# Two-layer decoder on eight cores: weight casts into used slots, the sines of later tiles and one norm placed later

## The diff under test

In the first stage the angles of both groups are put at fixed places of the attention, the sines of tiles 1 to 4 and the load of tile 1's table behind the attention, and the sines of tiles 5 to 7 behind the next norm; the angles of that group now lie in xT[1], so the input of tile 1 waits until their sines are stored. A load into a used slot (cast or reload) is not issued before the last rope job of the first tile. In stage 1 the norm and the jobs of the next tile (the third) begin after 40 instead of 20 pieces of the gate stream.

```diff
--- before.py
+++ after.py
@@ -326,14 +326,10 @@
         attn = attention_stream(A) if A is not None else []
         if s == 0:
             p.put("lam", 0)
-            more = []
+            for g in range(1, (NT + 6) // 4):
+                attn[36 * g:36 * g] = [(0.01, lambda g=g: p.put("angle", g))]
             if NT > 1:
-                p.put("angle", 1)
-                more += [lambda: p.put("sine", 1), lambda: p.put("trig", 1)]
-            if NT > 5:
-                more.append(lambda: p.put("angle", 2))
-                attn.append((0.01, lambda: p.put("sine", 2)))
-            attn[36:36] = [(0.01, thing) for thing in more]
+                attn += [(0.01, lambda: p.put("sine", 1)), (0.01, lambda: p.put("trig", 1))]
         if B is not None:
 
             ns(B, "l1", 7, 7)
@@ -407,13 +403,15 @@
                 ns(A, "f0", o - 1, 4)
         ns(A, "f0", 7, 4)
         nf(A, "f0")
+        if s == 0 and NT > 5:
+            p.put("sine", 2)
         run(rest[8:])
         main = gate_stream(A, 0, (0, 1), (2, 3), 0, NHC)
         tail = down_stream(A, 0, (0, 1), 0, 8)
         nxt = A + 1 if A + 1 < NT else None
         if nxt is not None:
             load_x(nxt)
-            split = 20
+            split = 40 if s == 1 else 20
             run(only(main[:split]))
             side = []
             for c in range(10):
@@ -459,6 +457,7 @@
     p.keep_at = {}
     first = {}
     reached = [0, 0]
+    quiet = index["rot", 0, 0, 15] + 1
     for g in range(len(p.use_of)):
         again = p.use_of[g] in first
         if again:
@@ -473,7 +472,7 @@
         p.slot_of.append(z)
         p.held_by.append(holder[z])
         if holder[z] is not None:
-            reached[again] = max(reached[again], index[p.ends[holder[z]]] + 1)
+            reached[again] = max(reached[again], index[p.ends[holder[z]]] + 1, quiet)
         p.load_at.setdefault(reached[again], []).append(g)
         holder[z] = g
     p.room_users = [[g for g in range(len(p.use_of)) if p.slot_of[g] in range(NRING + 4 * v, NRING + 4 * v + 4)] for v in range(2)]
@@ -568,6 +567,8 @@
 
         if g == 0:
             return start_up[:, 1024 + 1024 * i:2048 + 1024 * i].bitcast(F32)
+        if g == 2:
+            return xT[1][:, i, :]
         return hF[:, 2 * i:2 * i + 2, :].rearrange("p a b -> p (a b)").bitcast(F32)
 
     def bank(b, c0=0, n=512):
@@ -1036,8 +1037,10 @@
                 q.wait_ge(rstd_made, at["rstd", ("nf", t, w)])
                 if w == "f0":
 
+                    if NT > 1:
+                        q.wait_ge(trig_kept[1], 32 * len(group_tiles(1)))
                     for g in range(1, (NT + 6) // 4):
-                        q.wait_ge(trig_kept[g], 32 * len(group_tiles(g)))
+                        q.wait_ge(trig_turn[g], 2)
                 eng.scalar_tensor_tensor(out=dst[:, c, :], in0=xT[t % 2][:, c, :], scalar=prm[:, gcol + c:gcol + c + 1],
                                          in1=rstd[slot["rstd", ("nf", t, w)]][:], op0=ALU.mult, op1=ALU.mult).then_inc(h_made)
             elif k == "ss":
@@ -1173,8 +1176,6 @@
         if g == 0:
             m = 0
         q.wait_ge(pos_in[g], 16 * len(group_tiles(g)))
-        if g == 2:
-            q.wait_ge(trig_kept[1], 32 * len(group_tiles(1)))
         eng.tensor_copy(out=base, in_=ints).then_inc(step)
         q.wait_ge(step, m + 1)
         eng.tensor_scalar(out=base, in0=base, scalar1=prm[:P4, P_INVF:P_INVF + 1], scalar2=float(1.0 / (2 * np.pi)),
@@ -1285,6 +1286,8 @@
                 c = it[2]
                 if t >= 2:
                     q.wait_ge(x_out[t % 2][c], 16 * (t // 2))
+                elif t == 1 and NT > 5:
+                    q.wait_ge(trig_kept[2], 32 * len(group_tiles(2)))
                 eng.dma_start(out=xT[t % 2][:, c, :], in_=dr_x[t][:, c, :]).then_inc(x_in[t % 2][c], 16)
             elif k == "angle" and t == 0:
                 for g in range(1, (NT + 6) // 4):
```

## What the kernel has to compute

```python
def rope_tables(positions):
    inv = 1.0 / (ROPE_THETA ** (jnp.arange(0, HEAD_DIM, 2, dtype=jnp.float32) / HEAD_DIM))
    ang = positions.astype(jnp.float32)[..., None] * inv
    return jnp.cos(ang), jnp.sin(ang)

def diff_attention(h, cos, sin, w_qkv, q_norm, k_norm, lam_p, subln, w_o, layer_idx):
    q, k, v = jnp.split(h @ w_qkv, [DA_QK, 2 * DA_QK], axis=-1)
    q = apply_rope(rms_norm(q.reshape(B, S, DA_HEADS, 2, HEAD_DIM), q_norm), cos, sin)
    k = apply_rope(rms_norm(k.reshape(B, S, DA_HEADS, 2, HEAD_DIM), k_norm), cos, sin)
    # per head: a = softmax(q0 k0) - lam * softmax(q1 k1), causal; o = rms_norm(a @ v, subln)
    return o.reshape(B, S, DA_V) @ w_o

def reference(x, positions, ...):
    for l in range(DEPTH):
        h = rms_norm(x, attn_norm[l])
        x = x + (diff_attention(h, ...) if l == 0 else swa_sink_attention(h, ..., *shared_kv(x, ...)))
        g, u = jnp.split(rms_norm(x, ffn_norm[l]) @ w_gate_up[l], 2, axis=-1)
        x = x + (jax.nn.silu(g) * u) @ w_down[l]
    return x
```

## The kernel as it stood

| what | before |
|---|---|
| time, median of 3 runs | 3958.59 us (3956.53 to 3986.97) |
| time of the profiled execution | 3952.15 us |
| its span, slowest core | 3950.6 us |
| spans of the 8 cores | 3934.6 to 3950.6 us |
| mean granted TensorE clock of the cores | 0.955 to 0.958 |
| TensorE busy | 3534.0 us (89%) |
| VectorE, ScalarE, GpSimd busy | 47%, 47%, 6% |
| moved by DMA | 477.41 MB, mean 121 GB/s |

### Profiler output for the unedited kernel

One profiled execution on the slowest core, in us unless ns is written; L12 is line 12 of the kernel. 1 busy time (PEld: TensorE's weight loads), 2 busy tenths in 40 slices (PEclk: granted clock), 3 DMA queues, 4 the chain that ended last, 5 costly groups with the idle time before them and its releaser, 6 DMA issues.

```text
span 3950.6 us, 62132 instructions; the slowest of 8 cores (3934.6 to 3950.6 us)
## 1 busy us (share of the span) xinstructions
PE 3534.0 (89%) x20336; PEld 1653.5 (42%) x20336; DVE 1873.8 (47%) x3719; ACT 1850.6 (47%) x2730; POOL 217.4 (6%) x256
## 2 busy tenths in 40 slices
PE   5599799897999979899899988999899997989979
PEld 2334344343444434444344444444344443444434
DVE  4555454553536533355453654556354563434442
ACT  4453543545535456544533544354554545554341
POOL 2401200000000000000100010000100001000000
PEclk9599999998999999999999999999899999999989
DMA  9289967431235312254235332353223431114414
GB/s 197 59 201 204 213 125 186 153 119 54 86 102 172 133 49 70 71 170 139 80 108 171 132 119 70 107 177 132 69 79 104 168 134 55 69 66 149 135 59 149
DMA packets 161517, 477.41 MB, mean 121 GB/s; under 512 B 17176, under 2 KB 17432, under 8 KB 161208
## 3 DMA queue, kind: packets, MB, share of 16 engines
q1 hardware_dynamic: 143560, 424.96, 32.1%
q0 software_dynamic: 17648, 48.47, 8.2%
HBM read 455.90 MB, written 65.93 MB: 132 GB/s over the span
## 4 chain that ended last, share of the span: by engine, by line
PE 70%; DVE 8%; DMA 7%; ACT 7%; issue 6%; SPq 1%; DVEq 0%; POOL 0%; ACTq 0%; POOLq 0%
PE ps L840 25%; PE ps L852 14%; PE ps L743 7%; PE ps L828 6%; PE ps L806 5%; PE ps L780 4%; ACT PT L971 3%; DMA wscr<-V 2%; PE ps L764 2%; PE ps L869 2%; DMA wscr<-ring 2%; DMA wscr<-KT 2%; PE ps L864 1%; ACT rstd L913 1%; PE ps L756 1%
## 5 line engine op out<-in xcount | busy, mean ns | idle before, releaser
L840 PE MATMUL ps<-hF,ring 128*128 128x512 bf16 x4976 | 1206.0, 382 | 22.5 <-DVE hF L1041 15.2
L971 ACT ACTIVATE PT<-ps 128x1024 bf16<-128x1024 f32 (+1 forms) x764 | 698.7, 915 | 678.7 <-PE ps L782 485.1
L840 PEld LDWEIGHTS ps<-hF,ring 128*128 128x128 bf16 x4976 | 459.7, 98 | 558.3 <-issue 94.2
L852 PE MATMUL ps<-arena,ring 128*128 128x512 bf16 x2585 | 589.0, 381 | 15.0 <-DVE xT L1077 12.6
L806 PE MATMUL ps<-V,PT 128*128 128x129 bf16 x4352 | 367.7, 226 | 18.7 <-DVE PT L1099 9.9
L852 PEld LDWEIGHTS ps<-arena,ring 128*128 128x128 bf16 x2585 | 249.4, 98 | 313.8 <-issue 27.9
L806 PEld LDWEIGHTS ps<-V,PT 128*128 128x128 bf16 x4352 | 287.8, 101 | 153.3 <-issue 78.1
L780 PE MATMUL ps<-q,KT 64*128 64x512 bf16 (+3 forms) x640 | 230.8, 361 | 108.3 <-ACT PT L971 107.8
L1095 DVE TENSOR_TENSOR arena<-ps,sg 128x512 bf16<-128x512 f32 x352 | 243.5, 692 | 113.0 <-PE ps L840 83.5
L1051 DVE SCALAR_TENSOR_TENSOR qnb<-ps,prm,rstd 128x512 bf16<-128x512 f32 x208 | 155.9, 749 | 280.6 <-ACT rstd L915 280.3
L939 ACT ACTIVATE sqb<-xT 128x512 bf16<-128x512 f32 x256 | 153.6, 622 | 247.5 <-DVE xT L1073 154.6
(11 more groups left out here) (145 smaller groups left out, 3945.5 us busy)
## 6 DMA issues: line engine op xcount, KB each, us to landing
ring<-wscr SPq DMA_DIRECT2D x461, 512.0 KB, 3.5
ring<-wscr SPq DMA_DIRECT2D x217, 352.0 KB, 3.5
xT<-x SPq DMA_DIRECT2D x64, 256.0 KB, 6.6
out<-xT SPq DMA_DIRECT2D x64, 256.0 KB, 4.6
ring<-w POOLq DMA_DIRECT2D x29, 512.0 KB, 13.5
wscr<-ring SPq DMA_DIRECT2D x29, 512.0 KB, 10.7
KT<-w POOLq DMA_DIRECT2D x22, 512.0 KB, 16.5
wscr<-KT SPq DMA_DIRECT2D x22, 512.0 KB, 12.7
```

The source lines that it names most:

```text
L840: last = eng.matmul(bank(p.bank[grp]), lhsT=slab(it, kc * 256 + colo, 128), rhs=hF[:, kc, :], start=(kc == 0), stop=(kc == 7))
L852: last = eng.matmul(bank(p.bank[grp]), lhsT=slab(it, (kc % 11) * 128, 128), rhs=arena[:, kc, :], start=(kc == 0), stop=(kc == NHC - 1))
L971: eng.activation(out=PT[slot["pt", it]][:].rearrange("p (c n) -> p c n", c=2)[:, :, 0:N], in_=ps[:, b * 512:(b + 2) * 512].rearrange("p (c ...
```

## A guess before measuring

TensorE was taken to bound the whole span, with the change acting mainly in the first 240 us, where it waits. Casts, sines and norm were summed to about 16 us, giving 3942 us, range 3925 to 3958 us.

## Measured

Change in run time: -0.3%.

| what | before | after |
|---|---|---|
| time, median of 20 runs each | 3963.34 us | 3954.2 us |
| ratio of the undisturbed runs | | 0.997 (95% interval 0.9959 to 0.9982) |
| time of the profiled execution | 3952.15 us | 3949.54 us |
| its span, slowest core | 3950.6 us (core 4) | 3948.0 us (core 6) |
| spans of the 8 cores | 3934.6 to 3950.6 us | 3925.8 to 3948.0 us |

The change makes the kernel 0.3% faster, about 12 us. After the change this mean is 3948.9 us.

What follows compares the result with a forecast made beforehand.

Steps and rivals of the forecast that it cites:

- the casts: First tile, first 240 us: casts into used slots moved behind the last q/k job, forecast to gain about 16 to 18 us.
- the sines: First attention: sines of tiles 1 to 4 leave it, 3 us gained; two sines behind the second norm, 2 to 3 us back.
- The third tile's norm: The norm of the third tile, begun later by the change, was put at 0 to 2 us.
- the terms as they were given: Casts 16 to 18 us, sines 3 us more, 2 to 3 us back, third tile's norm 0 to 2 us.
- the long one of 11.4 us: First tile: TensorE's longest of eleven waits for q/k, 25.2 us together; forecast to go entirely.
- a third to a half of them: First tile: share forecast to go of TensorE's other 13.8 us of q/k waits, since the job's own chain stays.
- the later stage, which is held by transfers: At 300 to 350 us, DMA share 0.89: begins when the output projection frees its slots, so should move forward with everything ahead.
- the price of the sines' new places: 3 us gained in the first attention (two sines of 0.61 us, likely two table loads); 2 to 3 us lost behind the second norm.
- the wait of the second tile's input: Behind the second norm: this input waits for two sines now standing there, forecast to cost 2 to 3 us.
- The way to the other side: Strongest counter-case: casts put off crowd behind the jobs, first gates get slabs late, transfer-bound stage starts with fewer slabs; 3970 us.
- The table load: First attention, ScalarE's chain: a load of 1.28 us, likely two, counted with two sines of 0.61 us in the 3 us gain.

## Afterwards

### Why the prediction was right, and where it was wrong

The time lies within the range: 3942 us was predicted with 3925 to 3958 us, and 3954.2 us was measured (ratio 0.997, 0.9959 to 0.9982), no change by 1% as forecast. The direction held, and the size was 16 us against some 12 us. That closeness is in part luck. (What follows is read from the starts of VectorE's instructions, as the mean of the eight cores against the kernel before.) At 1100 us the casts are worth 11 us where 16 to 18 us were forecast, and the sines lose 6.5 us beside the other two parts where a gain of 0 to 1 us was forecast: together some 13 us too high. The third tile's norm was put 5 us too low. And the terms as they were given add up to 16 to 21 us, of which the forecast took the lowest.

- **The main cause of the outcome is that the casts into used slots were put behind the first tile's q/k jobs, and the prediction named it.** GpSimd issues the casts into used slots in the same queue as the rope products of the first tile's jobs, and once stood for 13.15 us behind the store of the slab before while TensorE waited for q/k. With that part alone the kernel took 3946.4 us against 3957.6 us, ratio 0.9971 (0.9958 to 0.9984): as much as the whole change gains.
- **Its size was set too high, at 16 to 18 us.** TensorE's waits for q/k fell from 25.2 to 13.0 us in the same number of waits. So the long one of 11.4 us went, and the others stayed, now at most 2.6 us each, where a third to a half of them was to go: the jobs' own chain holds them. The casts alone are worth 13 us at 320 us.
- **The prediction had the later stage, which is held by transfers, move forward with everything ahead of it. That holds for the casts and fails for the whole change.** With the casts alone, 11 of the 13 us were still there at 1100 us. With the whole change 16 us became 4 us in one wait of the first down projection, 12.1 to 17.8 us long on the eight cores where it was 0 to 8.5 us.
- **The step that failed is the price of the sines' new places: 3 us gained for leaving the attention and 2 to 3 us lost behind the norm.** The 3 us are there (15.2 us ahead at 190 us with them, 12.2 us without). The loss is 10 to 12 us, in one wait, in every kernel with all the sines at their new places. The prediction counted the wait of the second tile's input, and not what else stands behind it in SyncE's queue. The sines of tiles 5 to 7 are now stored from the room of that input; SyncE waits for the norm, for the sines and for their stores to land, and issues the store of the first slab of gate weights at 213.6 us (before: 208.0 us), although the work is 15 us ahead. It lands at 219.9 us, 5.5 us earlier than before, while with the casts alone it lands 12.2 us earlier. That store frees the slot from which a chain of stores and casts runs for over 100 us. With new sines alone the kernel was 2.8 us ahead at 320 us and 10.2 us behind at 1100 us, and it took 3976.3 us against 3961.4 us (3968.5 against 3958.1 us without the longest run of each). With all but the sines the kernel took 3942.4 us, ratio 0.9952 (0.9917 to 0.9987).
- **Placing the norm of the third tile later, put at 0 to 2 us, is worth 6 us.** Before the change, ScalarE stood for the third tile's input in stage 1, and TensorE waited 13.0 to 19.1 us for it on the eight cores; after it 2.9 to 6.1 us. With the norm back at its old place the advance stayed at 5 us between 600 and 1100 us; with the change it grew from 2.4 to 8.7 us, all of it between 600 and 800 us. About 10 us of wait are gone and 6 us are kept; where the other 4 us go was not tried.
- **The way to the other side, 3970 us by casts that crowd so that the first gates get their slabs late, did not come about.** The casts put off had landed by 137.9 us (median of the cores), some 40 us before the output projection. The stage did begin late, but through SyncE's order.
- The table load that the prediction took for part of the sines' cost shows as 1.28 us before and after the change. The Trainium skill, "ScalarE: Activation LUTs", section "What ACT_TABLE_LOAD costs", has 1283 ns for it, and the trace agrees; it adds 1380 ns of drain for each switch, which no run here measures by itself.

With only the sines of tiles 5 to 7 put back at the end of the attention, 6 of the 12 us lost by 335 us came back (the kernel took 3944.5 us, ratio 0.9967). The store of the first gate slab was then issued 16.5 us earlier and landed only 4.6 us earlier, as two casts were in flight beside it. Further up, the tables' stores and the load of the second tile's table still stood ahead of two slab stores, the second of which landed at 188.9 us where with the casts alone it landed at 180.0 us, and the load of the next slab was issued only at that landing. How much the sines of tiles 1 to 4 cost by themselves stays open.

### What to carry to other kernels

Before a piece of work moves, list the queue of every engine that has to wait for it, DMA issuers too: an engine that works in order and stands at one wait holds all that is behind it, and here one store of 0.5 MB, issued 17.7 us later than with the casts alone (213.6 against 195.9 us) and landed 6.7 us later (219.9 against 213.2 us), cost more than the 3 us that moving the sines brought. Compare the landings, not only the issues. Casts or loads that nobody needs soon belong behind the products that share their issuing queue, as long as the DMA engines have a gap before the data is needed. When a gain arrives in full and is gone later, compare the starts of the same instruction in both traces: the place where the difference jumps names the wait.

### What the runs showed of the hardware

The twelve casts issued in one burst, each 1 MB read as float32 and 0.5 MB written, landed 3.2 us apart (102.7 to 137.9 us for eleven steps, median of the cores), the same pace as before among stores and jobs at the end of the first tile (99.9 to 119.3 us in six steps). The store of the first gate slab, 0.5 MB, took 17.2 to 18.2 us from issue to landing in the four kernels in which the second tile's input and two casts were in flight beside it, and 6.3 to 8.1 us in the four in which only the input was. The store of another slab, beside one slab's store, took 3.5 us (188.5 to 192.0 us before the change), so the moment of issue says little about the moment at which a slot comes free.
